# Attention in a two-layer trunk: the order of scores, exponentials, copies and outputs across steps

### What is the reference?

```python
def block(args):
    qi, bi = args
    s = jnp.einsum('bqhd,bkhd->bhqk', qi, k, preferred_element_type=jnp.float32) * scale
    qpos = bi * Q_BLOCK + jnp.arange(Q_BLOCK)
    s = jnp.where(kpos[None, :] <= qpos[:, None], s, -1e30)
    pr = jax.nn.softmax(s, axis=-1).astype(v.dtype)
    return jnp.einsum('bhqk,bkhd->bqhd', pr, v)

o = lax.map(block, (qb, jnp.arange(nb)))
```

### What was edited?

TensorE and VectorE take scores and row maxima two steps ahead instead of one. ScalarE's queue has the exponential of step n ahead of the copies of step n-1; the exponential now waits itself for the turns of step n-2, which read its buffer. The copies of banks 4 and 5 signal one by one, so the turns into bank 4 wait for the copy of bank 4 alone. There are three `prob_t` buffers; the third is `junk`, so the first square of the next norm writes elsewhere. Outputs come two steps behind in odd steps and turn-backs three behind, and the convolution's tails move by a step or so.

```diff
@@ -168,7 +168,7 @@
         k_ring = [at(C, 5120, SEQ), at(C, 7168, SEQ)]
         prob = [at(A, 8192 + 1024 * u, SEQ) for u in range(2)]
         out_t = [at(C, 11296 + P * u, P) for u in range(2)]
-        prob_t = [at(A, 10240, TILES, P), at(A, 7168, TILES, P)]
+        prob_t = [at(A, 10240, TILES, P), at(A, 7168, TILES, P), at(junk, 0, TILES, P)]
         qk_sq = at(B, 5728, HEADS, QK)
         k_sq = at(B, 5728 + 768, HEADS, HEAD)
         pe_x = at(B, 8192, HEADS, ROPE)
...
@@ -363,7 +364,7 @@
         T_pe = steps("t_pe", [n for j in tiles for n in ([f"lo{j}"] + [f"hi{j}"] * (j >= 4))])
         X_act = steps("x_act", [f"exp{j}" for j in tiles], credit=1)
         X_max = steps("x_max", [f"max{j}" for j in tiles])
-        X_t = steps("x_t", [f"t{j}" for j in tiles], credit=1)
+        X_t = steps("x_t", [n for j in tiles for n in ([f"lo{j}"] + [f"hi{j}"] * (j >= 4))], credit=1)
         X_out = steps("x_out", [f"out{m}" for m in couples], credit=1)
         X_fin = steps("x_fin", [n for m in couples for n in (f"inv{m}", f"fin{m}")], credit=1)
...
@@ -460,6 +461,16 @@
         def span(x, start, n):
             return x[:, start:start + n] if isinstance(start, int) else x[:, bass.ds(start, n)]
+
+        def last_part(j):
+            return f"hi{j}" if j >= 4 else f"lo{j}"
+
+        STEPS = HEADS * TILES
+
+        def couple_at(n, lag):
+
+            k = n - lag
+            return k if 0 <= k < STEPS and k % 2 == 1 else None
         def block_loop(eng, n, step):
...
@@ -1045,14 +1057,16 @@
                                (1, c_square), (0, prepare, 1), (0, q_evac), (-1, z_cin), (0, k_evac), (0, z_square), (0, z_tanh)])
-                def prob_turned(hh, j):
+                def prob_turned(hh, n):
+                    j = n % TILES
                     w = min(j + 1, 4)
+                    dst = prob_t[n % 3]
                     act.wait_ge(*T_pe.after(hh, f"lo{j}"))
-                    ins = nc.scalar.copy(prob_t[j % 2][:, 0:w], bank(4, 0, w * P).rearrange("p (k q) -> p k q", q=P))
+                    nc.scalar.copy(dst[:, 0:w], bank(4, 0, w * P).rearrange("p (k q) -> p k q", q=P)).then_inc(*X_t.next(f"lo{j}"))
                     if j >= 4:
                         act.wait_ge(*T_pe.after(hh, f"hi{j}"))
-                        ins = nc.scalar.copy(prob_t[j % 2][:, 4:j + 1], bank(5, 0, (j - 3) * P).rearrange("p (k q) -> p k q", q=P))
-                    ins.then_inc(*X_t.next(f"t{j}"))
+                        nc.scalar.copy(dst[:, 4:j + 1], bank(5, 0, (j - 3) * P).rearrange("p (k q) -> p k q", q=P)
+                                       ).then_inc(*X_t.next(f"hi{j}"))
                 def couple_out(hh, m):
...
@@ -1060,30 +1074,36 @@
                     act.wait_ge(*O_pe.after(hh, f"o{m}"))
                     nc.scalar.copy(out_t[m % 2], bank(6, 0, P)).then_inc(*X_out.next(f"out{m}"))
-                def exps(hh, j):
-                    n = (j + 1) * P
+                def exps(hh, n):
+                    j = n % TILES
+                    cols = (j + 1) * P
+                    if n > 1:
+
+                        h2, j2 = (hh, j - 2) if j > 1 else (hh - 1, j - 2 + TILES)
+                        act.wait_ge(*T_pe.after(h2, last_part(j2)))
+                        settle(act, passed)
                     act.wait_ge(*X_max.after(hh, f"max{j}"))
-                    nc.scalar.activation(prob[j % 2][:, 0:n], banks(2 * (j % 2))[:, 0:n], ACT.Exp, bias=neg_max[:, j % 2:j % 2 + 1],
+                    nc.scalar.activation(prob[j % 2][:, 0:cols], banks(2 * (j % 2))[:, 0:cols], ACT.Exp, bias=neg_max[:, j % 2:j % 2 + 1],
                                          accum_out=denom[:, j:j + 1]).then_inc(*X_act.next(f"exp{j}"))
-                for n in range(HEADS * TILES):
+                for n in range(STEPS + 3):
                     hd, j = divmod(n, TILES)
-                    if n:
-                        prob_turned(HEADS * l + (n - 1) // TILES, (n - 1) % TILES)
-                    exps(HEADS * l + hd, j)
-                    if n and j % 2 == 0:
-                        couple_out(HEADS * l + (n - 2) // TILES, (n - 2) % TILES // 2)
+                    if n < STEPS:
+                        exps(HEADS * l + hd, n)
+                    if 0 <= n - 1 < STEPS:
+                        prob_turned(HEADS * l + (n - 1) // TILES, n - 1)
+                    if j == 0 and 0 <= hd - 5 < TAIL0:
+                        c_yT_evac(hd - 5, hd % 2, 0)
+                    k = couple_at(n, 2)
+                    if k is not None:
+                        couple_out(HEADS * l + k // TILES, k % TILES // 2)
                     if j == 5 and 0 <= hd - 4 < TAIL0:
                         c_tanh(hd - 4, hd % 2, 0)
-                    if j == 0 and 0 <= hd - 5 < TAIL0:
-                        c_yT_evac(hd - 5, hd % 2, 0)
-                    if n == HEADS * TILES - 3:
+                    if n == STEPS - 2:
                         act.wait_ge(*X_fin.after(HEADS * l + hd, "fin0"))
                         settle(act, passed)
                         norm(1)(0, 0, 0)
-                prob_turned(HEADS * l + HEADS - 1, TILES - 1)
-                couple_out(HEADS * l + HEADS - 1, TILES // 2 - 1)
                 turn(1)(0, 0, 0)
...
@@ -1475,28 +1495,31 @@
                                     wide(rden[:, :], 2, 2, HEAD), ALU.mult).then_inc(*X_fin.next(f"fin{m}"))
                 row_max(HEADS * l, 0)
-                for n in range(HEADS * TILES):
+                row_max(HEADS * l, 1)
+                for n in range(STEPS + 4):
                     hd, j = divmod(n, TILES)
-                    if n + 1 < HEADS * TILES:
-                        row_max(HEADS * l + (n + 1) // TILES, (n + 1) % TILES)
-                    if n > 1 and j % 2 == 1:
-                        finish(HEADS * l + (n - 2) // TILES, (n - 2) // TILES, (n - 2) % TILES // 2)
-                    if j == 7 and 0 <= hd - 3 < TAIL0:
-                        conv_centre(hd - 3, 0, 0)
+                    if n + 2 < STEPS:
+                        row_max(HEADS * l + (n + 2) // TILES, (n + 2) % TILES)
+                    k = couple_at(n, 3)
+                    if k is not None:
+                        finish(HEADS * l + k // TILES, k // TILES, k % TILES // 2)
+                    if n >= STEPS:
+                        continue
                     if j == 4 and 0 <= hd - 4 < TAIL0:
                         conv_scale(hd - 4, 0, 0)
                     if j == 6 and 0 <= hd - 4 < TAIL0:
                         conv_silu(hd - 4, 0, 0)
-                    if j == 2 and 0 <= hd - 5 < TAIL0:
+                    if j == 6 and 0 <= hd - 3 < TAIL0:
+                        conv_centre(hd - 3, 0, 0)
+                    if j == 1 and 0 <= hd - 5 < TAIL0:
                         conv_out(hd - 5, 0, 0)
-                    if n == HEADS * TILES - 1:
+                    if n == STEPS - 1:
                         v.wait_ge(late_loaded, N_LATE * l + N_LATE)
                         settle(v, passed)
                         norm(1)(0, 0, 0)
                     first = 12 * hd + j + max(j - 4, 0)
                     for k in range(first, min(first + 1 + (j >= 4), 3 * TAPS)):
                         taps(TILES - 3 + k // TAPS, (1 + k // TAPS) % 2, [k % TAPS], acc_last)
-                finish(HEADS * l + HEADS - 1, HEADS - 1, TILES // 2 - 1)
                 turn(1)(0, 0, 0)
...
@@ -1976,12 +1999,18 @@
                     mm(bank(b + j // 4, d, d + P), ident_b[:, :], mask_b[:, :], start=False, stop=True,
                        skip_group_check=True).then_inc(*S_pe.next(f"s{j}"))
-                def transposed(hh, j):
-
-                    h1, j1 = before(hh, j, 1)
-                    pe.wait_ge(*X_t.after(h1, f"t{j1}"))
+                def transposed(hh, n):
+
+                    j = n % TILES
+                    if n:
+                        h1, j1 = before(hh, j, 1)
+                        pe.wait_ge(*X_t.after(h1, f"lo{j1}"))
                     pe.wait_ge(*X_act.after(hh, f"exp{j}"))
                     for k in range(j + 1):
+                        if k == 4:
+                            h1, j1 = before(hh, j, 1)
+                            pe.wait_ge(*X_t.after(h1, last_part(j1)))
+                            settle(pe, passed)
                         ins = T(bank(4 + k // 4, P * (k % 4), P * (k % 4) + P), prob[j % 2][:, P * k:P * k + P], ident[:, :])
                         if k == min(j, 3):
                             ins.then_inc(*T_pe.next(f"lo{j}"))
...
@@ -1993,7 +2022,8 @@
                         pe.wait_ge(*R_act.before(end))
                         settle(pe, passed)
                     j = 2 * m
-                    pe.wait_ge(*X_t.after(hh, f"t{j + 1}"))
+                    n = TILES * head + j
+                    pe.wait_ge(*X_t.after(hh, last_part(j + 1)))
                     pe.wait_ge(*X_out.before(hh) if m == 0 else X_out.after(hh, f"out{m - 1}"))
                     settle(pe, passed)
...
```

(39 more changed lines are left out.)

### What does the profiler show before the change?

One profiled execution on the slowest core, in us unless ns is written; L12 is line 12 of the kernel. 1 busy time (PEld: TensorE's weight loads), 2 busy tenths in 40 slices (PEclk: granted clock), 3 DMA queues, 4 the chain that ended last, 5 costly groups with the idle time before them and its releaser, 6 DMA issues.

```text
span 2165.7 us, 34769 instructions
## 1 busy us (share of the span) xinstructions
PE 1985.7 (92%) x8952; PEld 1098.1 (51%) x8952; DVE 1033.4 (48%) x2327; ACT 638.2 (29%) x1521; POOL 374.1 (17%) x542
## 2 busy tenths in 40 slices
PE   6999789999969999989979997898999699999898
PEld 3555456655535545544435554666555354445443
DVE  3489867754341111125434897676543421111353
ACT  3333365522111111132133333555221111111321
POOL 2232100021012222210022221000210122222100
PEclk9999999999979999999989998999999799999999
DMA  7011241000389999965210112410003899999522
GB/s 252 15 29 29 55 160 30 26 20 30 133 322 393 389 382 375 389 233 202 83 29 15 29 29 60 155 30 26 20 30 136 313 389 384 373 378 370 178 96 97
DMA packets 122222, 361.97 MB, mean 167 GB/s; under 512 B 18853, under 2 KB 54005, under 8 KB 105220
## 3 DMA queue, kind: packets, MB, share of 16 engines
q1 hardware_dynamic: 105028, 318.74, 40.6%
q0 software_dynamic: 14784, 33.59, 4.2%
q10 hardware_dynamic: 2304, 8.39, 0.9%
HBM read 319.50 MB, written 59.51 MB: 175 GB/s over the span
## 4 chain that ended last, share of the span: by engine, by line
PE 76%; DMA 11%; DVE 5%; issue 4%; ACT 3%; SPq 1%; DVEq 0%; POOL 0%; ACTq 0%; POOLq 0%
PE ps L1806 30%; DMA region_c<-in_moe_w_up_dram 8%; PE ps L2169 7%; PE ps L1827 4%; PE ps L1969 4%; PE ps L2165 4%; PE ps L1985 4%; PE ps L2005 4%; PE ps L2190 4%; PE ps L1775 3%; PE ps L2184 2%; DMA region_a<-in_moe_w_up_dram 2%; PE ps L2150 2%; PE ps L1901 2%; PE ps L2091 2%
## 5 line engine op out<-in xcount | busy, mean ns | idle before, releaser
L1806 PE MATMUL ps<-region_b,region_c 128*128 128x512 f32 x1024 | 448.0, 593 | 2.8 <-DVE region_c L1271 2.7
L1806 PEld LDWEIGHTS ps<-region_b,region_c 128*128 128x128 f32 x1024 | 191.7, 190 | 226.9 <-issue 226.4
L1806 PE MATMUL ps<-region_a,region_c 128*128 128x512 f32 x512 | 224.3, 592 | 0.0
L1686 DVE SCALAR_TENSOR_TENSOR region_a<-region_a,ps 128x128 f32<-128x128 f32 x66 | 23.4, 354 | 385.5 <-ACT region_a L1134 385.5
L2169 PE MATMUL ps<-region_c,region_a 128*128 128x512 f32 x336 | 148.6, 595 | 14.1 <-DMA region_c<-in_moe_w_up_dram 13.9
L1806 PEld LDWEIGHTS ps<-region_a,region_c 128*128 128x128 f32 x512 | 96.5, 190 | 117.0 <-issue 117.0
L1969 PE MATMUL ps<-region_c 96*128 96x512 f32 (+3 forms) x384 | 146.6, 491 | 0.0
L1134 ACT ACTIVATE region_a<-ps 128x128 f32<-128x128 f32 x66 | 21.8, 331 | 363.1 <-PE ps L2169 242.4
L1466 DVE TENSOR_REDUCE neg_max<-ps 128x1 f32<-128x128 f32 (+7 forms) x128 | 96.9, 757 | 50.7 <-PE ps L1976 47.4
L1985 PE MATMUL ps<-ident,region_a 128*128 128x128 f32 x576 | 91.0, 285 | 26.5 <-ACT region_a L1066 25.0
L2169 PEld LDWEIGHTS ps<-region_c,region_a 128*128 128x128 f32 x336 | 62.1, 190 | 93.6 <-issue 93.6
(11 more groups left out here) (352 smaller groups left out, 3092.5 us busy)
## 6 DMA issues: line engine op xcount, KB each, us to landing
region_c<-in_moe_w_gate_dram SPq DMA_DIRECT2D x44, 1024.0 KB, 10.2
region_c<-in_moe_w_up_dram SPq DMA_DIRECT2D x44, 1024.0 KB, 17.1
region_c<-in_moe_w_down_dram SPq DMA_DIRECT2D x44, 1024.0 KB, 12.9
region_a<-in_moe_w_gate_dram SPq DMA_DIRECT2D x22, 1024.0 KB, 10.6
region_a<-in_moe_w_up_dram SPq DMA_DIRECT2D x22, 1024.0 KB, 17.4
region_a<-in_moe_w_down_dram SPq DMA_DIRECT2D x22, 1024.0 KB, 13.0
region_c<-choice_outputs SPq DMA_DIRECT2D x32, 512.0 KB, 4.5
qk_heads<-gains SPq DMA_DIRECT2D x32, 384.0 KB, 4.0
```

What stands on the lines that cost most here:

```text
L1806: ins = mm(dst, lhsT[:, k, :], w[:, k, a:b], start=(k == 0), stop=(k == KD - 1))
```

### How long did it take before?

| what | value |
| --- | --- |
| time, median of 3 runs (range) | 2171.34 us (2170.77 to 2174.62) |
| profiled execution, first to last instruction | 2165.7 us, 34,769 instructions |
| TensorE matmul busy / weight load busy | 1985.7 us (92%) / 1098.1 us (51%) |
| VectorE busy | 1033.4 us (48%) |
| ScalarE busy | 638.2 us (29%) |
| mean granted TensorE clock | 0.973 of full |
| turns of the probabilities (L1985), first to last start | 264.4 to 1512.3 us, in two layers |

### Faster or slower?

New time over old: 0.9884, so faster.

The changed kernel takes 2146.5 us (median of 4 runs, 2144.03 to 2146.81), against 2171.06 us for the kernel before in the same comparison: a ratio of 0.9884, 95% interval 0.9866 to 0.9903. It is faster by 24.6 us. The forecast was 2112 us and a gain of 59 us, with a range of 2088 to 2138 us, so the direction was right and the size was more than twice too large.

A forecast was written before the change was run, and what follows sets the result against it. The prediction took TensorE's waits for ScalarE's copies and exponential in attention as the limit; about 3.7 us a head would go, 59 us in all, from 2171.06 us to 2112 us, range 2088 to 2138.

The forecast's parts named there:

- nearly every step: Attention stages, some 163 us a layer: TensorE stops until ScalarE has copied both banks (0.47 us) and taken the exponential (1.12 us).
- the 3.7 us a head: Attention heads: the waiting time expected to go from each head, 59 us in all.
- up to 6.1 us a head: Chain bound in attention: time outside five TensorE lines holding 71.8% of 43.5 us; 98 us in 16 heads.
- The forecast's third figure: Before the turns in attention: 4.8 us plain idle in two heads, 38 us in 16, nearly all on the exponential.
- The forecast's other bound: TensorE's plain idle time in attention: 14.3 us a layer, 29 us in both; more is lost behind modelled ends.
- The cap that it took from VectorE's free time: Attention stages: VectorE, busy 117 us a layer, caps the gain at about 46 us a layer.
- The strongest case for a slower kernel: VectorE's late maxima delay exponential and copies; each of 128 steps pays some 0.15 us, ending at 2190 us; slower 0.04.

### Why the forecast had the direction right and the size wrong

The forecast held that TensorE stopped in nearly every step for a chain through ScalarE, copies and then exponential, and that scores two steps ahead with the exponential in front of the copies would free it. The wait and its cure were right, "nearly every step" was not. In seven heads, 56 steps, of the first layer before, the trace lists 14 gaps ahead of TensorE's matmuls, and the seven ahead of the eight turns of a head's last step, 1.44 us each, make 10.1 of the 12.81 us of idle time. In a head without convolution work (a plain head) these two are all that it lists, before the turns of the last step and before the outputs behind them:

```profile
302.01 1.09 PE L1985 MATMUL ps<-ident,region_a 128*128 128x128 f32 x8 [1.44 <-ACT region_a L1066]
303.92 1.97 PE L2005 MATMUL ps<-region_a,region_c 128*64 128x128 f32 x30 [0.33 <-ACT region_a L1054]
```

Ahead of the turns of its other steps no gap is listed: TensorE had other work to do while ScalarE copied.

The main cause of the measured outcome is that TensorE's waits for ScalarE went, 12.81 us of idle time in those seven heads before and 1.95 us in seven after, which is 10.86 of the 13.03 us that they gained, and that the gain ends there, at TensorE's own work. In a plain head TensorE was busy 18.84 of 20.72 us before and 18.29 of 18.36 us after, at the full granted clock both times. Six small products added to each head show the new limit: they raised the kernel before by only 6.1 us and left its plain head at 20.71 us, but raised the changed kernel by 19.6 us and its plain head from 18.36 to 19.43 us. Five small copies added on ScalarE in each head show the other side: a plain head of the kernel before, at the full clock, grew from 20.72 to 21.08 us, one of the changed kernel stayed at 18.36 us. The whole kernel before rose by 24.9 us with them, most of it not the copies' own time, the changed one not at all (2143.4 us against 2146.5 us).

Both halves of the change are needed. The exponential moved in front, with scores one step ahead, took 2196.77 us (1.1% slower than before), and the whole change with the copies in front again took 2268.52 us (4.5% slower). Only together do the exponential of step n and TensorE's work of the neighbouring steps run side by side. The third buffer for the turned probabilities, the later outputs and the signals of single banks were part of every run with scores two ahead, so their own worth is not shown.

The step that failed is the 3.7 us a head that the forecast let go; measured are 2.36 us in a plain head and 13.03 / 7 = 1.86 us on average over seven. The forecast took up to 6.1 us a head as time in which the chain that ended last stood on something other than TensorE's main lines. But a chain names one engine at a time. While it ran through ScalarE's copies and exponentials, TensorE was making scores beside them. In the stretch of 43.5 us, two heads, from which the forecast had this, TensorE was busy for 40.02 us and idle for 3.48. The scores' share of the chain there was 25.7% before and 44.9% after, which is 11.2 and 19.5 us.

The forecast's third figure, 4.8 us of idle time before the turns in two heads or 38 us in sixteen, was a misreading: that stretch begins and ends with the turns of a last step, so three such waits of 1.44 us were counted for two heads, the first of them ahead of the stretch. It could have been seen from the sum, as 38 us is more than the 29 us of all idle time.

The forecast's other bound was the good one: TensorE's plain idle time (the gaps that the profile shows), 14.3 us a layer or 29 us in all, against a measured gain of 24.6 us. The forecast set it aside because modelled ends hide part of each wait. If they do, it is little: a plain head got 2.36 us shorter where TensorE's plain idle time in it was 20.72 - 18.84 = 1.88 us. That the totals agree so well is partly luck: plain heads gained more than their idle time, heads with convolution less, and some 4.8 us were lost again at the ends of the two attention stages.

In matmul busy time 91% of a plain head was TensorE's before, and an added 1.3 us was free; at 18.29 of 18.36 us added work cost nearly its length. The Trainium skill, "Perfetto Trace Analysis", section "Identifying the Most-Contended Engine", says that TensorE's matmul busy share is not a good measure of how close it is to roofline, the peak that the engine could reach. No run here measures that distance. It is the added products, and not the 18.29 of 18.36 us alone, that show TensorE to set the pace of the changed kernel.

The forecast also let the heads with convolution work gain as much as the others. They gained less: 21.77 to 20.38 us in one of them, where TensorE, with the convolution's products, was busy for 20.07 us before and 19.93 us after, so that there was only 1.70 us of idle time to lose. It did not foresee that scores two steps ahead would reach the first head's last tiles before these had been loaded: a wait of 2.31 us in the first layer and 0.52 us in the second. The cap that it took from VectorE's free time, some 46 us a layer, was never reached.

The strongest case for a slower kernel was that late maxima hold up the exponential and the copies behind it. The changed kernel has such waits, 8.2 us in the 160 us of the first layer's stage, but TensorE has other work meanwhile. With the exponential in front and scores only one step ahead, late maxima were the outcome: ScalarE waited up to 1.86 us for one and the kernel lost 22 us. That one was late because its scores were, and not for the convolution's taps (multiply-adds on VectorE): VectorE had itself stood idle for 2.09 us until those scores came.

### What carries over to other kernels?

Take the gain of overlapping two engines from the idle time of the engine that will be left as the limit (29 us here), not from the share of the chain that it doesn't hold (98 us here); work that runs beside the chain, and so is not on it, comes onto it as soon as the waits go. The gain measured here was 24.6 us. When scores run further ahead, the consumer that frees their buffer has to come forward with them; here each half alone was slower than neither. A few repeated products or copies, put in the suspected place in both kernels, tell which engine sets the pace; read the price from heads at the same granted clock, as added waits can bring a lower clock with them.

### What did the runs show of the hardware that was not expected?

Inside attention TensorE's clock fell from the upper towards the lower of its two levels (2.4 and 1.2 GHz) where its queue had stood still. In the changed kernel, after the 2.31 us wait for the first head's late tiles, the window from 273 to 279 us has a mean granted clock of 0.72, where the kernel before has 1.00:

```profile
273.00:279.00 6.00, 5.63 (x25) 3.70 (x26) 2.54 (x6) 1.41 (x4) 0.00 (x0) 0.72 0.98 335
```

With five copies added on ScalarE in the kernel before, the idle time ahead of the eight turns grew from 1.44 to 1.84 us, and three of the seven head intervals of the first layer, and four of the second's, had a clock of 0.92 to 0.93. One of them was 1.63 us longer than the head before it with the same work. But a wait of the same 1.84 us, which ended at 302.89 us, was followed by no fall, so these runs do not tell what decides it. The Trainium skill, "TensorE: Matmul & The Clock Gate", section "What's actually happening", says that the clock is set by how busy TensorE has recently been; the falls seen here came after waits, which agrees.
